# Causal attention inside an MLA/GLA block: mask by VectorE instead of a matmul, values three units behind the scores, heads normalised in pairs

**Trace summary.** How to read it: one execution, slowest core, us unless ns; L and a number is a source line. 1 busy time by engine, 2 the same in 40 slices (tenths; PEclk the granted TensorE clock), 3 DMA queues, 4 the chain that set the end, 5 groups by cost and what they waited for, 6 DMA issues and landing times.

```text
span 762.3 us, 12033 instructions; the slowest of 8 cores (753.6 to 762.3 us)
## 1 busy us (share of the span) xinstructions
PE 714.1 (94%) x3704; PEld 342.3 (45%) x3704; DVE 387.4 (51%) x628; ACT 438.0 (57%) x781; POOL 61.9 (8%) x153
## 2 busy tenths in 40 slices
PE   3979998999999999999998999899999999999996
PEld 2534444444444444433334555344444444444442
DVE  6856654655355131366655988523222333233676
ACT  5777578788888798666665777522222111111544
POOL 5312010000000000000002333210000000000000
PEclk9999999999999999999999999999999999999999
DMA  8946081000000000600053554789210200000696
GB/s 206 251 131 118 9 130 21 1 15 1 1 15 1 1 1 1 110 2 0 1 101 52 73 85 88 116 162 198 54 39 6 50 2 1 0 1 1 218 308 247
DMA packets 37759, 53.71 MB, mean 70 GB/s; under 512 B 27569, under 2 KB 28081, under 8 KB 35650
## 3 DMA queue, kind: packets, MB, share of 16 engines
q1 hardware_dynamic: 34386, 33.48, 17.0%
q0 software_dynamic: 3312, 19.47, 14.9%
HBM read 56.28 MB, written 8.39 MB: 85 GB/s over the span
## 4 chain that ended last, share of the span: by engine, by line
PE 74%; ACT 7%; issue 7%; DVE 5%; DMA 5%; POOL 1%; DVEq 0%; ACTq 0%; SPq 0%; POOLq 0%
PE psum L994 15%; PE psum L920 7%; PE psum L1004 7%; PE psum L989 7%; PE psum L890 6%; PE psum L936 6%; PE psum L908 6%; PE psum L823 5%; PE psum L983 4%; PE psum L786 3%; DMA arena<-x 2%; PE psum L927 2%; ACT arena L1102 2%; DMA arena<-arena 2%; PE psum L801 1%
## 5 line engine op out<-in xcount | busy, mean ns | idle before, releaser
L1102 ACT ACTIVATE arena<-psum 128x1024 bf16<-128x1024 f32 (+1 forms) x160 | 145.8, 934 | 30.4 <-PE psum L890 15.4
L1196 ACT ACTIVATE arena<-psum 128x512 f32<-128x512 f32 x64 | 38.2, 597 | 155.3 <-PE psum L994 155.3
L994 PE MATMUL psum<-arena 128*128 128x512 bf16 x512 | 121.0, 379 | 0.0
L936 PE MATMUL psum<-arena 128*128 128x512 bf16 x384 | 90.3, 384 | 1.3 <-ACT arena L1158 1.3
L890 PE MATMUL psum<-arena 96*128 96x512 bf16 (+1 forms) x320 | 89.1, 347 | 2.2 <-ACT arena L1102 2.0
L908 PE MATMUL psum<-arena 128*128 128x512 bf16 (+1 forms) x320 | 84.7, 346 | 5.1 <-DVE arena L1390 5.0
L994 PEld LDWEIGHTS psum<-arena 128*128 128x128 bf16 x512 | 50.0, 98 | 60.7 <-issue 0.5
L823 PE MATMUL psum<-arena 128*128 128x512 bf16 x256 | 74.1, 378 | 0.8 <-ACT arena L1030 0.4
L989 PE MATMUL psum<-arena 128*128 128x512 bf16 x256 | 60.5, 379 | 0.0
L920 PE MATMUL psum<-arena 128*128 128x512 bf16 x256 | 58.2, 380 | 0.4 <-DVE arena L1321 0.4
L1495 DVE SCALAR_TENSOR_TENSOR arena<-arena,psum 128x512 bf16<-128x512 f32 x32 | 22.0, 688 | 70.8 <-ACT arena L1196 70.8
(11 more groups left out here) (150 smaller groups left out, 1001.0 us busy)
## 6 DMA issues: line engine op xcount, KB each, us to landing
arena<-x SPq DMA_DIRECT2D x32, 512.0 KB, 8.5
arena<-w_blocks POOLq DMA_DIRECT2D x16, 1024.0 KB, 10.8
out<-arena SPq DMA_DIRECT2D x15, 512.0 KB, 4.0
arena<-w_cq POOLq DMA_DIRECT2D x3, 256.0 KB, 14.2
arena<-arena SPq DMA_DIRECT2D x12, 64.0 KB, 2.3
arena<-w_uq POOLq DMA_DIRECT2D x1, 576.0 KB, 10.7
arena<-w_ckv POOLq DMA_DIRECT2D x1, 512.0 KB, 22.2
arena<-w_ukv POOLq DMA_DIRECT2D x1, 512.0 KB, 15.3
```

The lines of the kernel that those rows point to most:

```text
L936: mm = engine.matmul(bank(b), lhsT=w[:, kc, (m % 4) * 128:(m % 4 + 1) * 128], rhs=hT[:, kc, c * 512:(c + 1) * 512], start=(kc == 0), stop= ...
L994: mm = engine.matmul(bank(b), lhsT=wg[:, kc, cols], rhs=hT[:, kc, sl], start=(kc == 0), stop=(kc == 7))
L1102: engine.activation(out=PT[u % NPT][:, :, n0:512], in_=bank2(b)[:, :, n0:512], func=AF.Exp, scale=SCALE).then_inc(B.drained[b], 1)
L1196: engine.activation(out=yt[n % 2], in_=bank(b), func=AF.Tanh, scale=0.5).then_inc(B.drained[b], 1)
```

**Old kernel.**

- time, median of 3 runs: 760.86 us (760.44 to 761.4)
- profiled execution: 763.82 us, span of its slowest core (core 4) 762.3 us
- spans of the cores: 753.6 to 762.3 us
- busy over the span: PE 714.1 us (94%), ACT 438.0 us (57%), DVE 387.4 us (51%)
- granted TensorE clock: 0.994 to 0.999
- chain that ended last: PE 74%, ACT 7%, issue 7%, DVE 5%, DMA 5%

**Computes.**

```python
def mla_attention(q, k, v):        # q, k: (B, S, 8, 96); v: (B, S, 8, 64)
    ...
    def block(args):
        i, qi = args
        s = jnp.einsum('bqhd,bkhd->bhqk', qi, k, preferred_element_type=jnp.float32) * scale
        qpos = i * Q_BLOCK + jnp.arange(Q_BLOCK)
        s = jnp.where(kpos[None, :] <= qpos[:, None], s, -jnp.inf)
        p = jax.nn.softmax(s, axis=-1)
        return jnp.einsum('bhqk,bkhd->bqhd', p.astype(v.dtype), v)
    ...

def reference(...):
    ...
        o_mla = mla_attention(q, k, v_mla).reshape(B, S, MLA_WIDTH)
        y_mla = (o_mla * jax.nn.silu(z_mla)) @ w_proj_mla[l]
    ...
```

**Change tried.**

1. The mask matmuls go. VectorE instead takes, after the exponential, the elementwise minimum of each diagonal 128x128 square of PT with a tile that holds 0 where the key is ahead of the query and 3e38 elsewhere, both squares of a unit in one instruction; the value matmuls of a diagonal unit wait for it.
2. Value matmuls run three units behind the scores (two before), with four PT tiles (three before).
3. At the end of each block ScalarE writes Ln of the sums, and VectorE copies the values, each out of the output bank, which then is free. Once per pair of blocks (both heads), ScalarE takes Exp(-x) on all 128 rows and VectorE multiplies copied values by it, 128 rows at once.
4. The weight by which pieces are dealt depends on the query chunk: 1.2, 0.73, 0.57, 0.5 for a unit of chunk 0, 1, 2, 3 (before 1.0, and 1.2 for the last unit of a block).

```diff
--- before.py
+++ after.py
@@ -21,7 +21,8 @@
     0, 384, 640, 672, 1184, 1696, 2208, 3232, 3248, 4272, 5296)
 NXB = 4
 NXS = 6
-NPT = 3
+NPT = 4
+LAG = 3
 UNITS = 40
 SCALE = 96.0 ** -0.5
 TWO_PI = 2 * math.pi
@@ -197,10 +198,11 @@
     def weight(u):
         p, c, hh, k = units[u]
-        return 0.6 + 0.6 if k == 2 * c + 1 else 1.0
+        return (1.2, 0.73, 0.57, 0.5)[c]
     ends = [v for v, (p, c, hh, k) in enumerate(units) if k == 2 * c + 1]
-    for u in range(len(units) + 5):
+    for u in range(len(units) + LAG + 3):
         if u < len(units):
             if u % UNITS == 0:
                 p = u // UNITS
@@ -220,12 +222,18 @@
                 fill, done, cost = [f for g in groups for f in group(g)], 0, 0.0
                 total = sum(weight(v) for v in range(u, u + UNITS))
             out.append(("S", u))
-        if u - 3 in ends:
-            out.append(("rcp", ends.index(u - 3)))
-        if 2 <= u < len(units) + 2:
-            out.append(("PV", u - 2))
-        if u - 4 in ends:
-            out.append(("scale", ends.index(u - 4)))
+        if u - LAG - 1 in ends and ends.index(u - LAG - 1) % 2 == 1:
+            out.append(("inv", ends.index(u - LAG - 1) // 2))
+        if u - LAG - 2 in ends and ends.index(u - LAG - 2) % 2 == 1:
+            out.append(("scale", ends.index(u - LAG - 2) // 2))
+        if 1 <= u < len(units) + 1 and units[u - 1][3] >= 2 * units[u - 1][1]:
+            out.append(("mask", u - 1))
+        if LAG <= u < len(units) + LAG:
+            out.append(("PV", u - LAG))
+        if u - LAG in ends:
+            n = ends.index(u - LAG)
+            out += [("ln", n), ("vcp", n)]
         if u < len(units):
             cost += weight(u)
             until = min(len(fill), int(math.ceil(len(fill) * cost / total)))
@@ -322,11 +330,12 @@
     slots = [A.tile(BF16, 4096) for _ in range(4)]
     off_oT = (A.top + 63) // 64 * 64
     oT = r3(A.tile(BF16, 4 * S), 4)
+    off_junk = (A.top + 63) // 64 * 64
     junk = A.tile(BF16, D)
     ident_b = A.tile(BF16, 128)
     ident_f = A.tile(F32, 128)
     ones_b = A.tile(BF16, 128)
-    maskb = A.tile(BF16, 128)
+    keepb = A.tile(BF16, 128)
     mask01 = A.tile(BF16, 128)
     eps_t = A.tile(F32, 1)
     half_t = A.tile(F32, 1)
@@ -358,8 +367,12 @@
     alr = at(o_Q, F32, S)[96:128, :]
     wga = at(o_Q + 8192, F32, 512)[96:128, :]
     V = [r3(at(o_V + 6144 * i, BF16, NT * 192), NT) for i in range(2)]
-    PT = [r3(at(o_PT + 2048 * i, BF16, 1024), 2) for i in range(NPT)]
-    rc = [at(o_rc + 2048 * i, F32, 512) for i in range(2)]
+    off_PT = [base + o_PT + 2048 * i for i in range(NPT - 1)] + [off_junk]
+    PT = [r3(A.at(off_PT[i], BF16, 1024), 2) for i in range(NPT)]
+    PTd = [{n0: r3(A.at(off_PT[i] + 2 * n0, BF16, 1280), 2)[:, :, 0:128] for n0 in (0, 256)} for i in range(NPT)]
+    rc = at(o_rc, F32, 512)
+    Vt = at(o_rc + 2048, F32, 512)
     Kall = r3(at(o_K, BF16, 4 * S), 4)
     cqT = r3(at(o_cq, BF16, 3 * S), 3)
     ckvT = r3(at(o_ckv, BF16, 2 * S), 2)
@@ -431,6 +444,12 @@
     def block_ends(u):
         p, c, hh, k = UN[u]
         return k == 2 * c + 1
+    def on_diagonal(u):
+        p, c, hh, k = UN[u]
+        return k >= 2 * c
+    MASKS = [u for u in range(NU) if on_diagonal(u)]
     n_misc = 0
     for hf in range(2):
@@ -457,7 +476,7 @@
             B.take(st, 2 + 2 * (st[1] % 2))
         elif st[0] == "PV" and block_ends(st[1]):
             n = block_of(st[1])
-            B.take(("O", n), 6 + n % 2, fills=0)
+            B.take(("O", n), 6 + n % 2, drains=2, fills=0)
     evac = {}
     for st in GATES:
         if st[0] == "vg":
@@ -528,7 +547,7 @@
     d_q0 = [sem(f"d_q0_{c}") for c in range(NC4)]
     d_k1 = sem("d_k1")
     d_q = [None] + [sem(f"d_q{p}") for p in range(1, 4)]
-    p_pv, a_rln, a_rc = sem("p_pv"), sem("a_rln"), sem("a_rc")
+    p_pv, v_mask, a_rc, v_on = sem("p_pv"), sem("v_mask"), sem("a_rc"), sem("v_on")
     d_wga, d_gla = sem("d_wga"), sem("d_gla")
     a_gexp, a_gln, v_scan, a_dec, a_gB, a_gC = (
         sem("a_gexp"), sem("a_gln"), sem("v_scan"), sem("a_dec"), sem("a_gB"), sem("a_gC"))
@@ -887,15 +906,16 @@
                         e.wait_ge(d_k0[kt // 4], 32)
                     else:
                         e.wait_ge(d_k1, 32)
-                    mm = engine.matmul(bank(b + m)[:, n0:512], lhsT=Kall[0:96, i, kt * 128:(kt + 1) * 128], rhs=Qall[0:96, i, c * 512 + n0:(c + 1) * 512], start=True, stop=(j < 0))
-                    if j >= 0:
-                        mm = engine.matmul(bank(b + m)[:, n0:n0 + 128], lhsT=ident_b, rhs=maskb, start=False, stop=True)
+                    mm = engine.matmul(bank(b + m)[:, n0:512], lhsT=Kall[0:96, i, kt * 128:(kt + 1) * 128], rhs=Qall[0:96, i, c * 512 + n0:(c + 1) * 512], start=True, stop=True)
                 last_of(st, mm)
             elif st[0] == "PV":
                 u = st[1]
                 p, c, hh, k2 = UN[u]
                 n = block_of(u)
-                evacuated(("S", u))
+                if on_diagonal(u):
+                    e.wait_ge(v_mask, MASKS.index(u) + 1)
+                else:
+                    evacuated(("S", u))
                 e.wait_ge(g_vones, 1 if p % 2 == 0 else 2)
                 b = B.of["O", n][0]
                 if k2 == 0:
@@ -1094,29 +1114,33 @@
                 n0 = unit_n0(u)
                 b = filled(st)
                 if u >= NPT:
                     e.wait_ge(p_pv, u - NPT + 1)
+                elif u == NPT - 1:
+                    e.wait_ge(a_xss, NT)
                 elif u == 0:
                     for j in range(5):
                         evacuated(("lat", 3, j))
                 engine.activation(out=PT[u % NPT][:, :, n0:512], in_=bank2(b)[:, :, n0:512], func=AF.Exp, scale=SCALE).then_inc(B.drained[b], 1)
-            elif st[0] == "rcp":
+            elif st[0] == "ln":
                 n_o = st[1]
-                u = ENDS[n_o]
                 b = B.of["O", n_o][0]
-                slo = 64 if UN[u][2] == 0 else 0
-                k = n_o % 2
+                vlo, slo = (0, 64) if n_o % 2 == 0 else (64, 0)
                 if n_o == 0:
                     for c in range(NC4):
                         e.wait_ge(d_k0[c], 32)
                     e.wait_ge(d_k1, 32)
-                if n_o >= 2:
-                    evacuated(("O", n_o - 2))
-                e.wait_ge(p_pv, u + 1)
-                engine.activation(out=rc[k][slo:slo + 64, :], in_=bank(b)[slo:slo + 64, :], func=AF.Ln).then_inc(a_rln, 1)
-                e.wait_ge(a_rln, n_o + 1)
-                engine.activation(out=rc[k][slo:slo + 64, :], in_=rc[k][slo:slo + 64, :], func=AF.Exp, scale=-1.0).then_inc(a_rc, 1)
+                e.wait_ge(v_on, n_o // 2)
+                e.wait_ge(p_pv, ENDS[n_o] + 1)
+                engine.activation(out=rc[vlo:vlo + 64, :], in_=bank(b)[slo:slo + 64, :], func=AF.Ln).then_inc(B.drained[b], 1)
+            elif st[0] == "inv":
+                j = st[1]
+                for n_o in (2 * j, 2 * j + 1):
+                    evacuated(("O", n_o))
+                engine.activation(out=rc, in_=rc, func=AF.Exp, scale=-1.0).then_inc(a_rc, 1)
         e.wait_ge(p_pv, NU)
@@ -1233,7 +1257,7 @@
         TS(out=ident_f, in0=iota_i, scalar1=0, scalar2=None, op0=ALU.is_equal).then_inc(v_const, 1)
         e.wait_ge(v_const, 1)
         CP(out=ident_b, in_=ident_f).then_inc(v_const, 1)
-        TS(out=maskb, in0=iota_i, scalar1=0, scalar2=-30000.0, op0=ALU.is_lt, op1=ALU.mult).then_inc(v_const, 1)
+        TS(out=keepb, in0=iota_i, scalar1=0, scalar2=3e38, op0=ALU.is_ge, op1=ALU.mult).then_inc(v_const, 1)
         TS(out=mask01, in0=iota_i, scalar1=0, scalar2=None, op0=ALU.is_ge).then_inc(v_const, 1)
@@ -1381,13 +1405,28 @@
                 piece_done(st[1])
         for st in ATTN:
-            if st[0] == "scale":
+            if st[0] == "mask":
+                u = st[1]
+                evacuated(("S", u))
+                TT(out=PTd[u % NPT][unit_n0(u)], in0=PTd[u % NPT][unit_n0(u)], in1=keepb.unsqueeze(1).to_broadcast([128, 2, 128]), op=ALU.min).then_inc(v_mask, 1)
+            elif st[0] == "scale":
+                j = st[1]
+                p, c, hh, k2 = UN[ENDS[2 * j]]
+                e.wait_ge(a_rc, j + 1)
+                TT(out=oT[:, p, c * 512:(c + 1) * 512], in0=Vt, in1=rc, op=ALU.mult).then_inc(v_on, 1)
+            elif st[0] == "vcp":
                 n_o = st[1]
-                p, c, hh, k2 = UN[ENDS[n_o]]
-                vlo, slo = (0, 64) if hh == 0 else (64, 0)
                 b = B.of["O", n_o][0]
-                e.wait_ge(a_rc, n_o + 1)
-                TT(out=oT[vlo:vlo + 64, p, c * 512:(c + 1) * 512], in0=bank(b)[vlo:vlo + 64, :], in1=rc[n_o % 2][slo:slo + 64, :], op=ALU.mult).then_inc(B.drained[b], 1)
+                vlo = 64 * (n_o % 2)
+                if n_o == 0:
+                    for c in range(NC4):
+                        e.wait_ge(d_k0[c], 32)
+                    e.wait_ge(d_k1, 32)
+                e.wait_ge(v_on, n_o // 2)
```

(2 more changed lines are left out.)

**Forecast.** TensorE was taken to bound the attention stage, busy 209.16 of 222 us. From 760.9 us, less 7.5 for mask matmuls, less 4 for waits, plus 2 for new waits, came about 751.4 us, range 747 to 758.

**After the run.** The edit saved 0.83% of the run time.

| | before | after |
|---|---|---|
| time, us | 760.73, median of 4 (760.44 to 761.4) | 756.44, 753.9, 753.16 |
| ratio to before | | 0.9917, 95% interval 0.9888 to 0.9946 |
| profiled execution, us | 763.82 | 756.44 |
| spans of the cores, us | 753.6 to 762.3 | 746.3 to 754.9 |
| attention stage on core 4, us | 219.3 | 212.1 |

A fourth execution of the changed kernel took 850.15 us, with one die at a granted clock of 0.85 to 0.88; such executions are left out of every time here. The change makes the kernel faster by 0.8%, some 6.3 us by the ratio, where 9.5 were forecast; 753.9 lies in the forecast range.

What follows compares the result with a forecast made beforehand.

Steps and rivals of the forecast that it cites:

- The mask matmuls cost TensorE about 7.5 us of work: Attention stage: removing 128 mask matmuls, each followed by the next after 0.06 us, saves about 7.5 us, not 24.8.
- What TensorE need not do comes off the end: Attention stage: TensorE, busy 209.16 of 222 us, sets the length, so work removed from it shortens the stage.
- The waits recovered, 4 of 7 us: TensorE waits 5.0 us for the normalising multiply and 2.0 us for the exponential; 4 of these 7 us are saved.
- mostly slack: ScalarE loses half of its 32 Exp of 628 ns, about 10 us, counting only where TensorE waits for it.
- The minimums: VectorE gains 64 minimums, 256 elements wide, at an estimated 0.35 us each, 22 us in all.
- New waits, 2 us charged: Chunk 0 evacuations beside masks, and Ln waiting on the single pair of copy tiles, cost 2 us of new waits.
- The slower side, 764 us: In-order VectorE delays diagonal value matmuls and piece evacuations: 64 units lose 0.2 us each, gate handover 2 us; slower 0.08.

**Why the time was forecast well and the reason was not.**

The main cause is the pair normalisation. In it each block's output bank is freed by a Ln and a copy, and the Exp and the multiply come once for both heads. The kernel before with that part alone took 752.63 us, ratio 0.9892 (0.9875 to 0.9910), against 753.9 us and 0.9917 (0.9888 to 0.9946) for the whole change; the changed kernel with the old normalisation took 759.89 us, ratio 0.9990 (0.9977 to 1.0004), although its mask matmuls stayed away. The other parts together gave nothing that the times resolve. "Stage" below is the attention stage, 219.3 us before and 212.1 after.

The forecast was 751.4 us, as 760.9 less 7.5 for the mask matmuls, less 4 for waits recovered, plus 2 for new waits. Step by step:

- **The mask matmuls cost TensorE about 7.5 us of work: right as work.** Their rows show 219 ns of busy time each, but the next matmul started 0.06 us later, and in the changed kernel with the mask back on TensorE the stage's busy time was 7.0 us higher than with no mask at all (207.5 and 200.5 us), 55 ns for each of 128. The Trainium skill, page "TensorE: Matmul & The Clock Gate", section "Step-by-step: what each phase is for", gives 55.6 ns as measured between matmuls of 128 columns, and this case's trace agrees with that; the 81 ns that the section "Back-to-back issue gap" gives for a stream with weight loads is not what this kernel shows.
- **"What TensorE need not do comes off the end": wrong, and the step that failed.** It was argued from a busy share of 209 of 222 us. With the mask alone moved to VectorE the kernel took 762.9 us, ratio 1.0017 (1.0000 to 1.0034), and the stage 221.9 us: TensorE was busy 5.7 us less and idled 8.3 us more, 19.9 us against 11.6. The value matmuls waited 7.5 us for the minimums. In the one of these nine waits that was followed through the timeline, VectorE, in order, copied a dealt piece (1.39 us) ahead of the minimum although the unit's exponential had ended, and two units of distance did not cover exponential, piece and minimum. A 94% share of busy time left 6% of idle time, and that was as large as the whole gain looked for.
- **The waits recovered, 4 of 7 us: right in mechanism, undersized by half.** The normalisation alone took 8.5 us off the stage (219.3 to 210.8) on a core undisturbed by a DMA, and TensorE's idle time fell from 11.6 to 4.5 us. The wait of 5.0 us for the output bank went to zero, as the forecast's reason has it; this alone is more than the 4 us counted on. The rest of the fall in idle time is in waits before dealt pieces, 3.9 to 2.1 us, and for exponentials, 2.0 to 1.6; the remaining 1.4 us of the stage are busy time, as estimated from nine waits less, each of which leaves 0.16 us of the last matmul's record uncovered. The forecast called the 10 us taken from ScalarE "mostly slack". ScalarE's work in the stage did fall from 184.5 to 175.6 us, as the Exp comes once for two blocks at the same 0.62 us, and the waits for its exponentials hardly moved in the kernel before. They did in the changed kernel: there, with the old normalisation, score matmuls waited 5.5 us for exponentials and not 1.3, and value matmuls 4.2 us for the output bank. So with TensorE's mask work gone, the late instructions of an engine that is busy for 84% of the stage were no slack. Which half of the part does it, the early copy out of the bank or the shared Exp, no run separates.
- **The minimums: 0.35 us each were estimated, 0.285 measured.** The estimate scaled the f32 time of 512 elements, 0.69 us, by the width. The Trainium skill, page "VectorE: DVE Perf Modes", section "Side-by-side: where the cycles go for N=2048 bf16", lets a two-source operation on 16-bit data with unit step do two elements a cycle, with a start of some 150 cycles; its figures give estimates of 0.30 us for the minimum and 0.70 us for the f32 multiply, and the trace agrees (0.285 and 0.69). No part of the outcome hangs on this.
- **New waits, 2 us charged: too little, for a part that was read as cheap.** Leaving the minimums out shortened the stage by 1.8 us, which is about what was charged for all. But three units of distance, the fourth tile and the new dealing together cost 4.9 us more while the mask was on TensorE (210.8 to 215.7 us). With the mask moved, the new dealing costs 3.3 us in waits (212.1 us against 208.8 with the old dealing once its DMA wait is taken off) and gives about as much back by hiding that wait, so the old dealing left the time at 752.2 us, ratio 0.9877 (0.9856 to 0.9899). The waits of pieces for evacuations, which the forecast named, are there, 9.3 us against 3.9 before. Only 2.3 us of them fall while the exponentials of chunk 0 run, where it placed them; most come at the start of chunk 1 and later.
- **The slower side, 764 us, rested on VectorE holding up diagonal units.** This is what the mask alone does (762.9 us). The third unit of distance, with its fourth tile, keeps it from the changed kernel: with values two units behind and three tiles again, the wait for the minimum is 6.8 us and not 0.3, and the stage 2.3 us longer, 755.27 us in all.

So the forecast came within 3 us by luck, as its errors offset one another: the mask term was credited with 7.5 us that by itself it does not bring, the normalisation with 4 of the 8.5 that it does, and the new waits were charged with 2 us, where later values and the new dealing alone put 4.9 back. The parts do not add: moving the mask is worth a loss of 2.6 us of the stage in the kernel before, and a gain of 3.6 where normalisation, distance and dealing are already changed.

Open: how the 4.9 us divide between distance, tiles and dealing; whether early copy or shared Exp carries the normalisation's gain; whether mask and normalisation without later values and new dealing would do better than either; and whether normalisation and mask with the old dealing and three units of distance (752.2 us, ratio 0.9877, 0.9856 to 0.9899) is really ahead of the whole change, whose interval it overlaps.

**What to carry to other kernels.**

When the busiest engine idles for 6% of a stage, taking 3% of its work away may only lengthen its waits: ask for each piece of work removed which other engine's chain then becomes the one that ends last (here 7.5 us of waits for the minimum), and whether the engine that takes the work over can do it inside the distance that the schedule leaves. Work of the second engine that stands ahead of a bank's release can be worth more than its share of busy time says: copying out early to free the bank, with half as many Exp, gained 8.5 us of the stage here for 11 us of extra work on an engine with room. A busy sum that falls may also only say that there are fewer waits, so compare the stage's length first. A change of several parts that nets out well may hold one part that does all and others that cancel: put each part alone into the kernel before.

**What the runs showed of the hardware.**

ScalarE took as long for 64 rows of 512 elements as for 128 (628 ns for Exp on 64 rows, 622 ns on 128), and so did VectorE's f32 multiply (688 ns on 64 rows, one operand in PSUM, and 691 ns on 128 rows in SBUF): both heads in one instruction cost one head's time.

A wait for a DMA from SBUF to SBUF early in the stage varied between the cores of one execution, from none to 2.5 us with the normalisation alone and from 1.2 to 3.3 with the old dealing, and lengthened an otherwise equal stage by as much (with the normalisation alone, 210.8 us without it and 213.0 with 2.3 us of it).

TensorE's clock could fall after such a wait and make it dearer. With the normalisation alone, after waits of 1.9 and 2.5 us on two cores, matmuls of 512 columns started 0.43 us apart in place of 0.22 at first, and the stage was 214.0 and 214.5 us. The length of the wait alone does not tell: with the old dealing the clock held through waits of 2.3 and 2.9 us on two cores, and fell after 1.9 us on another.
